# Splitting the FFN's norm preparation and interleaving it with the group before

## What was changed

The preparation of a group is split in two: prepA (load, square, scale on ScalarE) and prepB (transposes and evictions). The next group's prepA is placed in program order between the current group's gate and up products and its down projection, and its prepB behind the down projection. The normed tiles get four buffers in place of two. The output tile ot is gone: the squares of the down projection are written into sgt, the scaled result into one tile otmp, and the sum and the store use x1's own buffer. Apart from this, the range reduction subtracts two pi in two steps, its float32 value and the rest.

```diff
+TWO_PI_HI = float(np.float32(TWO_PI))
+TWO_PI_LO = TWO_PI - TWO_PI_HI
...
-        stt("dve", dst, KF, float(-TWO_PI), dst, ALU.mult, ALU.add, R, W)
+        stt("dve", dst, KF, float(-TWO_PI_HI), dst, ALU.mult, ALU.add, R, W)
+        stt("dve", dst, KF, float(-TWO_PI_LO), dst, ALU.mult, ALU.add, R, W)
...
-    ot = [AR.alloc([D], F32) for _ in range(2)]; b_ot = [Buf("ot0"), Buf("ot1")]
-    fhn = [AR.alloc([D], BF16) for _ in range(2)]; b_fhn = [Buf("fhn0"), Buf("fhn1")]
-    fst = [AR.alloc([8], F32) for _ in range(2)]; b_fst = [Buf("fst0"), Buf("fst1")]
+    otmp = AR.alloc([D], F32); b_otmp = Buf("otmp")
+    fhn = [AR.alloc([D], BF16) for _ in range(4)]; b_fhn = [Buf("fhn%d" % i) for i in range(4)]
+    fst = [AR.alloc([8], F32) for _ in range(4)]; b_fst = [Buf("fst%d" % i) for i in range(4)]
...
-    for (row0, ng, ydst, yrow0) in groups:
-        nt = ng // 128
-        for j in range(nt):
-            X1, bX1 = x1r[xi_ % 2], b_x1r[xi_ % 2]
-            H_, bH = fhn[xi_ % 2], b_fhn[xi_ % 2]
-            s_, bs = fst[xi_ % 2], b_fst[xi_ % 2]
+    def prepA(grp):
+        (row0, ng, ydst, yrow0) = grp
+        for j in range(ng // 128):
+            X1, bX1 = x1r[xi[0] % 2], b_x1r[xi[0] % 2]
+            xi[0] += 1
+            H_, bH = fhn[j], b_fhn[j]
+            s_, bs = fst[j], b_fst[j]
             dma("sp", X1, x1d[row0 + j * 128:row0 + (j + 1) * 128, :], [], [bX1], bX1)
             act(H_, X1, AF.Square, [bX1], [bH, bs], accum=s_[:, 0:1])
...
+    def prepB(grp):
+        (row0, ng, ydst, yrow0) = grp
+        for j in range(ng // 128):
+            H_, bH = fhn[j], b_fhn[j]
             for half in range(2):
                 bk, bb_ = pbank()
...
-        if row0 == 0:
-            issue_ffn_weight_loads()
+
+    def gate_up(grp):
...
+    def down_tail(grp):
+        (row0, ng, ydst, yrow0) = grp
+        for j in range(ng // 128):
+            s_, bs = fst2[j % 2], b_fst2[j % 2]
+            X1, bX1 = x1r[xi[0] % 2], b_x1r[xi[0] % 2]
+            xi[0] += 1
             dma("sp", X1, x1d[row0 + j * 128:row0 + (j + 1) * 128, :], [], [bX1], bX1)
...
-                act(O[:, half * 512:(half + 1) * 512], bk, AF.Square, [bb_], [bO, bs], accum=s_[:, half:half + 1])
+                act(sgt[half][:, 0:512], bk, AF.Square, [bb_], [b_sgt[half], bs], accum=s_[:, half:half + 1])
...
-                stt("dve", O[:, sl_], bk, s_[:, 4:5], gpf_row[:, sl_], ALU.mult, ALU.mult, [bb_, bs, b_gpf_row], [bO])
-            tt("dve", O, O, X1, ALU.add, [bO, bX1], [bO])
-            dma("sp", ydst[yrow0 + j * 128:yrow0 + (j + 1) * 128, :], O, [bO], [], bO)
+                stt("dve", otmp[:, sl_], bk, s_[:, 4:5], gpf_row[:, sl_], ALU.mult, ALU.mult, [bb_, bs, b_gpf_row], [b_otmp])
+            tt("dve", X1, X1, otmp, ALU.add, [b_otmp, bX1], [bX1])
+            dma("sp", ydst[yrow0 + j * 128:yrow0 + (j + 1) * 128, :], X1, [bX1], [], bX1)
+
+    prepA(groups[0])
+    prepB(groups[0])
+    issue_ffn_weight_loads()
+    for gi, grp in enumerate(groups):
+        gate_up(grp)
+        if gi + 1 < len(groups):
+            prepA(groups[gi + 1])
+        down_tail(grp)
+        if gi + 1 < len(groups):
+            prepB(groups[gi + 1])
```

More of the change, by code:

```diff
@@ L1037, in build_nc @@
     groups = [(g * GT, GT, yp, g * GT) for g in range(SEQ // GT)] + [(SEQ, 128, ys, 0)]
-    oi = 0
-    xi_ = 0
-    for (row0, ng, ydst, yrow0) in groups:
-        nt = ng // 128
-        for j in range(nt):
-            X1, bX1 = x1r[xi_ % 2], b_x1r[xi_ % 2]
-            H_, bH = fhn[xi_ % 2], b_fhn[xi_ % 2]
-            s_, bs = fst[xi_ % 2], b_fst[xi_ % 2]
-            xi_ += 1
+    xi = [0]
+    def prepA(grp):
[5 more added lines that the diff above has]
+            s_, bs = fst[j], b_fst[j]
             dma("sp", X1, x1d[row0 + j * 128:row0 + (j + 1) * 128, :], [], [bX1], bX1)
```

## The program it belongs to

```python
def rms_norm(x, g):
    y = xf * lax.rsqrt(jnp.mean(xf * xf, axis=-1, keepdims=True) + EPS)
    return (y * g.astype(jnp.float32)).astype(x.dtype)

    # in hybrid_layer, D_MODEL = 1024, D_FF = 2816
    mix = jnp.concatenate([o_gla, y5], axis=-1) @ w_o
    x = x + rms_norm(mix, g_post_mix)
    h = rms_norm(x, g_pre_ffn)
    f = (jax.nn.silu(h @ w_gate) * (h @ w_up)) @ w_down
    x = x + rms_norm(f, g_post_ffn)
```

## Where the time went without the edit

| | us |
|---|---|
| time, median of 2 runs | 2415.42 (2383.0 and 2447.84) |
| profiled execution: its own time | 2380.02 |
| its span, slowest core | 2378.4 |
| spans of the 8 cores | 2357.4 to 2378.4 |
| busy in the span: TensorE matmul | 1289.6 (54%) |
| VectorE | 785.2 (33%) |
| ScalarE | 677.0 (28%) |
| share of TensorE in the chain that ended last | 46% |
| x1 loads (34 of 512 KB), median from issue to landing | 4.4 each |

### One profiled run, no edit

One profiled execution on the slowest core, in us unless ns is written; L12 is line 12 of the kernel. 1 busy time (PEld: TensorE's weight loads), 2 busy tenths in 40 slices (PEclk: granted clock), 3 DMA queues, 4 the chain that ended last, 5 costly groups with the idle time before them and its releaser, 6 DMA issues.

```text
span 2378.4 us, 26048 instructions; the slowest of 8 cores (2357.4 to 2378.4 us)
## 1 busy us (share of the span) xinstructions
PE 1289.6 (54%) x8808; PEld 784.2 (33%) x8808; DVE 785.2 (33%) x1667; ACT 677.0 (28%) x1296; POOL 52.7 (2%) x146
## 2 busy tenths in 40 slices
PE   0004545026555564655557465624297496793985
PEld 0004444024334342433435243312143242341434
DVE  0064201124536344453534436363122112122121
ACT  0210313124333252333424233222311312213112
POOL 0320001000000000000000000000000000000000
PEclk9999957556666776666667666757599698896997
DMA  0520894311010010101001010101542102002011
GB/s 17 168 65 0 102 129 75 70 34 36 1 54 1 17 37 0 54 1 53 1 4 51 0 54 1 36 1 35 179 129 85 53 1 97 10 18 89 1 54 37
DMA packets 42534, 110.03 MB, mean 46 GB/s; under 512 B 10121, under 2 KB 18674, under 8 KB 40450
## 3 DMA queue, kind: packets, MB, share of 16 engines
q1 hardware_dynamic: 38098, 90.80, 12.3%
q0 software_dynamic: 1472, 17.30, 5.8%
q10 hardware_dynamic: 2832, 0.26, 0.1%
HBM read 105.31 MB, written 37.63 MB: 60 GB/s over the span
## 4 chain that ended last, share of the span: by engine, by line
PE 46%; ACT 15%; DMA 15%; DVE 13%; issue 8%; SPq 1%; DVEq 1%; ACTq 0%; POOL 0%; POOLq 0%
PE bank L239 41%; DVE arena L254 7%; ACT arena L251 6%; PE bank L237 5%; ACT arena L266 4%; DMA arena<-wd_bf 2%; DVE arena L262 2%; ACT L251 2%; DMA arena<-sgla 2%; DMA arena<-wu_bf 2%; DMA arena<-xp 2%; DVE arena L258 2%; DMA arena<-w_in 1%; DMA arena<-x_scratch 1%; DMA arena<-s_c_re 1%
## 5 line engine op out<-in xcount | busy, mean ns | idle before, releaser
L239 PE MATMUL bank<-arena 128*128 128x512 bf16 (+13 forms) x7036 | 1148.7, 331 | 895.5 <-DVE arena L254 186.4
L239 PEld LDWEIGHTS bank<-arena 128*128 128x128 bf16 (+7 forms) x7036 | 690.5, 124 | 1345.2 <-issue 1038.6
L254 DVE TENSOR_TENSOR arena<-arena 128x256 f32<-128x256 f32 (+7 forms) x824 | 356.2, 436 | 361.3 <-ACT arena L251 262.7
L251 ACT ACTIVATE arena<-bank 128x512 f32<-128x512 f32 (+7 forms) x355 | 171.1, 487 | 586.3 <-PE bank L239 570.0
L237 PE MATMUL bank<-arena 128*64 128x64 bf16 (+6 forms) x1772 | 144.4, 273 | 180.2 <-ACT arena L266 169.5
L251 ACT ACTIVATE arena<-arena 128x1 f32<-128x1 f32 (+7 forms) x188 | 100.1, 533 | 263.8 <-DVE arena L262 107.0
L237 PEld LDWEIGHTS bank<-arena 128*64 128x64 bf16 (+2 forms) x1772 | 94.0, 124 | 235.4 <-issue 222.3
L254 DVE TENSOR_TENSOR arena<-arena,bank 128x512 bf16<-128x512 f32 (+1 forms) x110 | 66.9, 608 | 284.5 <-PE bank L239 266.6
L262 DVE SCALAR_TENSOR_TENSOR arena<-arena,bank 64x128 f32<-64x128 f32 (+2 forms) x232 | 82.5, 356 | 208.5 <-PE bank L239 159.2
L251 ACT ACT_TABLE_LOAD x85 | 109.1, 1283 | 89.1 <-PE bank L239 60.4
L266 ACT CAST arena<-bank 64x256 bf16<-64x256 f32 (+7 forms) x166 | 70.1, 422 | 141.9 <-PE bank L239 139.9
(11 more groups left out here) (29 smaller groups left out, 216.7 us busy)
## 6 DMA issues: line engine op xcount, KB each, us to landing
arena<-x_scratch SPq DMA_DIRECT2D x34, 512.0 KB, 4.4
arena<-xp SPq DMA_DIRECT2D x32, 512.0 KB, 4.2
x_scratch<-arena SPq DMA_DIRECT2D x17, 512.0 KB, 2.9
arena<-w_in SPq DMA_DIRECT2D x8, 1032.0 KB, 9.5
yp<-arena SPq DMA_DIRECT2D x16, 512.0 KB, 3.1
wg_bf<-w_gate POOLq DMA_DIRECT2D x8, 704.0 KB, 12.7
wu_bf<-w_up POOLq DMA_DIRECT2D x8, 704.0 KB, 13.2
wd_bf<-w_down POOLq DMA_DIRECT2D x22, 256.0 KB, 4.2
```

Of the source, the lines that this page charges most:

```text
L239: ins = e.matmul(o, lhsT=l, rhs=r, start=st, stop=sp_)
L251: return S.op("act", lambda e: e.activation(out, in_, func, **kw), reads, writes)
L254: return S.op(eng, lambda e: e.tensor_tensor(out, a, b, op), reads, writes)
```

## Measured

The kernel now needs 3.3% less time.

| | before, us | after, us |
|---|---|---|
| time, median | 2393.22 (10 runs) | 2304.37 (11 runs) |
| ratio after/before, 95% interval | | 0.9672 [0.9631, 0.9714] |
| profiled execution: its own time | 2380.02 | 2294.89 |
| its span, slowest core | 2378.4 | 2293.3 |
| TensorE matmul busy | 1289.6 (54%) | 1285.2 (56%) |

The kernel became 3.3% faster by the ratio, about 78 us of 2376 us. Some executions of either kernel are disturbed and take some 30 to 80 us more, which is why the medians of the table, taken over all runs, give a different ratio; the interval leaves those runs out. The times themselves give a little less than 78 us: five of the ten before lie between 2373 and 2383 us with a mean of 2376.5, eight of the eleven after between 2295 and 2314 with a mean of 2303.0, so about 73 us, or 0.969, which is inside the interval.

A forecast was written before the change was run, and what follows sets the result against it. TensorE was taken as the bound inside an FFN group and nearly idle between groups; three gaps at 21.6 us and one at 11.3 save 76 us, giving 2304 to 2307 or 2339; it said 2320 us, range 2288 to 2372.

The forecast's parts named there:

- The sum of gaps: Between FFN groups' down and gate projections, TensorE's three full gaps save 21.6 us each, the short one 11.3: 76 us.
- The step that carried it: In the remaining gap, ScalarE and VectorE take turns on h2T: 31 evictions at 0.46 us follow the tail, 14.3 us.
- That norms under the down projection cost nothing: Loads and norms run on ScalarE behind the current down projection, which waits only for PSUM banks, seven going round.
- The likeliest time: Whole kernel: 2320 us, where the two lower runs gave 2304 to 2307 and the median 2415.4 gave 2339.
- The way to slower: 0.52 clock in four down projections, 38 us longer each, 152 in all, 2459 us; slower by over 2%: 0.02.
- The reason given against it: Rows of the kernel before show full clock right after pauses, against a 0.52 clock in the down projections.

## Looking back

### Why the prediction was right

The prediction gave 2320 us in a range of 2288 to 2372 and faster by over 2% with a chance of 0.88; the measured median is 2304.37 us, and the ratio 0.9672 [0.9631, 0.9714].

**Main cause.** The next group's loads of x1 and its four norms no longer stand between two groups' matmuls; they run under the down projection. Shown by one edit: with them put back behind the down projection and all else of the change kept, the kernel took 0.9969 [0.9931, 1.0007] of the time before, against 0.9672 with them ahead of it. The gap of TensorE between a down projection and the next gate projection went from 41.3 us before to 39.9 us in that run and to 19.5 us in the changed kernel. With only the loads of the next group's first two tiles issued early, and the norms behind, it was 30.3 us and the kernel took 0.985: loads and norms each hold about half.

**The sum of gaps** in the prediction was 76 us less: three full gaps from 41.3 to 19.7 and a short one from 19.9 to 8.6. The traces show 40.2, 41.3 and 40.4 going to 19.5, 19.5 and 19.2, and 19.9 going to 8.1; together 75.4 us less. That the sum comes within 1 us is in part luck: one gap of the kernel before was taken for all three, 2.0 us too much together, and the new gaps were put 1.4 us too long together. The step that carried it, that the remaining evictions cannot overlap and take 0.46 us each behind the tail's addition, was right: when h2T was split into eight buffers for the scheduler and each PSUM bank evicted by one engine, so that the engines no longer took turns, the gap fell further, to 9.1 us, and the kernel to 0.952 of the time before.

**That norms under the down projection cost nothing** was right. ScalarE was held until 1939.2, 11.6 us into the down projection, and TensorE ran its 176 matmuls in 38.15 us as before. The new handling of x1 did make one addition wait, 2.22 us for a load in the second tile's tail, far from the end of TensorE's stage.

**What remains of the traces' difference.** The two profiled executions differ by 85.1 us, the gaps account for 75.4. The rest lies ahead of the first down projection. On the slowest cores the changed kernel's first norm began 7.9 us earlier, a stretch in which it differs only by two small instructions. Nothing shows that the change did this: the start of the first norm differs by up to 23 us between the cores of one execution, its mean over the eight cores is 1659.1 us before and 1655.5 after, and with loads and norms put back behind the down projection, which leaves this stretch as the change made it, it is 1662.4.

The first group itself did become shorter. From its first norm to its first gate projection it took 37.9 us against 41.9 on the slowest cores, and 37.1 to 38.6 against 40.0 to 42.1 on all eight. All norms now come first, so the loads of the third and fourth tile start earlier, and with them the queue of weight loads behind: its first was issued 7.7 us after the first norm began, before 11.7. On the slowest core the wait for the down weights, 11.5 us against 9.3, gave half of it back; as means over the cores both waits are 10.9 us, and some 3 us of the gain stay. The run with loads and norms put back has this too (36.9 to 39.2 us), so it belongs to the split and is part of that run's 0.9969. The prediction left it out.

**The likeliest time** was set at 2320 us, 13 to 16 us above the 2304 to 2307 us that the sum gave from the two lower times of the kernel before (2383.0 and 2380.0). It leaned towards the median of the two timed runs, 2415.4 us, which lay 65 us apart. By the later runs the kernel before takes about 2376 us, and 2376 - 76 is 2300, where the changed kernel's runs have a mean of 2303. Here the mechanism's size was right and the base was not.

**The way to slower**, that TensorE might get the low clock in the down projections after shorter pauses, did not come: the granted clock was 1.00 in the down projection and 0.97 in the gate and up projections after the change. The reason given against it, that the rows before show full clock right after pauses, misread them. Directly behind the gap of 41.3 us the first ten matmuls of the gate projection took 4.42 us, 0.44 us each, against 38.15 / 176 = 0.22 us in the down projection. The low clock reaches a few us into the gate projection in both kernels (after the change the first twelve took 4.98 us), and the whole stage of 352 matmuls, for a group of 512 rows, took 77.7 to 78.8 us before and 78.2 to 78.8 us after. It is over long before the down projection begins. The price of this way was also put a little high: at 0.52 a down projection of 38.15 us would be 35 us longer, not 38.

### What to carry to other kernels

When one group's preparation stands between two groups' matmuls, count what must stay in the gap before judging an overlap: here prepA could go, but tail and evictions could not, and 19.5 of 41.3 us stayed. Splitting the stage into phases by itself brought next to nothing here (0.9969), since each engine works in program order and the second phase queued behind the whole first; the gain came when the first phase was placed under work of another engine. One name for a large tile in a scheduler makes two engines take turns on it: after a restructuring look at who releases whom in the gap that remains, for that false dependency, taken away together with giving each PSUM bank to one engine, was worth another 1.5% (0.967 to 0.952).

### What was not expected of the hardware

An eviction of 128 x 128 from PSUM shows 0.35 us on VectorE and 0.37 us on ScalarE. In turns between the engines the step is 0.46 us; on one engine without waits it is 0.26 us (16 in 4.22 and 4.23 us), less than its own row. So an eviction that must wait for the other engine's to complete costs 0.2 us more than one that waits for nothing, and a chain of 32 takes 14.7 us where two engines apart take 4.2 us each. How much of the 0.2 us is the change of engine, and how much any wait for a completion would cost on one engine, no run shows.

The Trainium skill, page "Perfetto Trace Analysis", section "Optimizing Scalar/DVE Operations", says that the acknowledgement of a write overlaps with the next instruction, so that the profiled latency is longer than the engine's busy time. By that, the trace agrees in kind: 0.35 us shown, 0.26 us as a step. The page's factor of about two is for the data-access overhead alone, about 125 ns for VectorE on PSUM, and not for the whole instruction, whose ratio here is 1.3 to 1.4. An estimate from that figure, 0.26 us plus one more 0.125 us, gives a row of 0.39 us; the trace shows 0.35 us.
